# A hybrid decoder layer: queries and keys of heads 1 to 3 projected inside the attention

**Profile.** How to read it: one execution, slowest core, us unless ns; L and a number is a source line. 1 busy time by engine, 2 the same in 40 slices (tenths; PEclk the granted TensorE clock), 3 DMA queues, 4 the chain that set the end, 5 groups by cost and what they waited for, 6 DMA issues and landing times.

```text
span 1112.9 us, 15704 instructions
## 1 busy us (share of the span) xinstructions
PE 1055.9 (95%) x5257; PEld 866.3 (78%) x5257; DVE 861.1 (77%) x1238; ACT 724.7 (65%) x956; POOL 135.9 (12%) x158
## 2 busy tenths in 40 slices
PE   3999999999888899999999999999999999999995
PEld 2888777777667688888888888888888888888872
DVE  5411266661998877768999999999999999999996
ACT  6312366652887622235887888888788888878863
POOL 1000000011000100002151211112121111212010
PEclk8999999999999899999999999999999999999998
DMA  7121111100040374466989999999999999999798
GB/s 244 54 76 39 38 38 38 38 1 1 2 154 1 100 266 152 152 241 272 395 349 409 406 390 380 390 377 386 386 379 387 378 387 382 393 383 376 287 387 313
DMA packets 58793, 273.32 MB, mean 246 GB/s; under 512 B 13088, under 2 KB 23488, under 8 KB 38272
## 3 DMA queue, kind: packets, MB, share of 16 engines
q1 hardware_dynamic: 49264, 255.20, 59.7%
q0 software_dynamic: 9344, 17.06, 4.1%
q10 hardware_dynamic: 144, 0.52, 0.1%
HBM read 255.97 MB, written 33.55 MB: 260 GB/s over the span
## 4 chain that ended last, share of the span: by engine, by line
PE 60%; DVE 4%; DMA 1%; ACT 1%; issue 0%; SPq 0%; DVEq 0%; POOLq 0%; ACTq 0%
PE ps_moe L69 18%; PE ps_moe L71 18%; PE ps_moe L73 18%; PE ps_moe L1495 2%; PE ps_moe L1540 1%; PE ps_moe L1278 1%; DVE w_lo L1460 1%; DVE qkvT L2002 1%; DVE wout_lo L1062 1%; PE ps_moe L1268 1%; DMA y_second<-y_d 0%; DMA y_d<-y_sb,entries 0%; PE ps_moe L1291 0%; PE ps_moe L1261 0%; PE ps_moe L1982 0%
## 5 line engine op out<-in xcount | busy, mean ns | idle before, releaser
L1460 DVE TENSOR_TENSOR w_lo<-qkvT,w_hi 128x1024 fp32r<-128x1024 f32 x192 | 223.9, 1225 | 3.0 <-ACT w_hi L1456 0.6
L1456 ACT ACTIVATE w_hi<-qkvT 128x1024 fp32r<-128x1024 f32 x192 | 192.5, 1057 | 13.3 <-PE ps_moe L73 13.3
L69 PE MATMUL ps_moe<-w_hi,x_hi 128*128 128x512 f32 x520 | 163.6, 396 | 1.2 <-DVE x_lo L1513 1.1
L71 PE MATMUL ps_moe<-w_lo,x_hi 128*128 128x512 f32 x520 | 160.9, 391 | 0.0
L73 PE MATMUL ps_moe<-w_hi,x_lo 128*128 128x512 f32 x520 | 160.4, 390 | 0.0
L1460 DVE TENSOR_TENSOR w_lo<-gate_up,w_hi 128x1024 fp32r<-128x1024 f32 x128 | 148.2, 1226 | 2.1 <-ACT w_hi L1456 0.4
L1456 ACT ACTIVATE w_hi<-gate_up 128x1024 fp32r<-128x1024 f32 x128 | 126.5, 1056 | 4.9 <-PE ps_moe L73 4.9
L73 PEld LDWEIGHTS ps_moe<-w_hi,x_lo 128*128 128x128 f32 x520 | 97.6, 188 | 21.1
L71 PEld LDWEIGHTS ps_moe<-w_lo,x_hi 128*128 128x128 f32 x520 | 97.6, 188 | 21.0
L69 PEld LDWEIGHTS ps_moe<-w_hi,x_hi 128*128 128x128 f32 x520 | 95.1, 188 | 19.5 <-DVE x_lo L1513 1.3
L69 PE MATMUL ps_proj<-hT_hi,k_parts 128*128 128x512 f32 x256 | 84.4, 401 | 1.6 <-DVE hT_lo L356 1.6
(11 more groups left out here) (269 smaller groups left out, 1838.2 us busy)
## 6 DMA issues: line engine op xcount, KB each, us to landing
qkvT<-in_w_exp_gate SPq DMA_DIRECT2D x32, 1024.0 KB, 8.6
qkvT<-in_w_exp_up SPq DMA_DIRECT2D x32, 1024.0 KB, 15.4
gate_up<-in_w_exp_gate SPq DMA_DIRECT2D x32, 1024.0 KB, 8.7
gate_up<-in_w_exp_up SPq DMA_DIRECT2D x32, 1024.0 KB, 15.4
qkvT<-in_w_exp_down SPq DMA_DIRECT2D x16, 2048.0 KB, 15.4
down<-in_w_exp_down SPq DMA_DIRECT2D x16, 2048.0 KB, 15.4
w_raw<-in_w_in SPq DMA_DIRECT2D x10, 1024.0 KB, 5.2
hn_d<-qkvT SPq DMA_DIRECT2D x16, 512.0 KB, 3.7
```

The costliest lines, as they stand in the source:

```text
L69: nc_mm(o, lh, rh[h], start=start, stop=False)
L71: nc_mm(o, lh, rl[h], start=False, stop=False)
L1456: act.activation(two(w_hi, r), raw_unit(u, par), ACT.Copy).then_inc(q.split_high, 1)
L1460: dve.tensor_tensor(two(w_lo, r), raw_unit(u, par), two(w_hi, r).bitcast(F32), ALU.subtract).then_inc(q.split_low, 1)
```

**Old kernel.**

| | before |
|---|---|
| median of 3 runs | 1115.19 us (1112.93 to 1117.44) |
| profiled execution: its span, and the timed run nearest to it | 1112.9 us, 1112.93 us |
| TensorE matmul busy | 1055.9 us (95%) |
| TensorE weight loads busy | 866.3 us (78%) |
| VectorE busy | 861.1 us (77%) |
| ScalarE busy | 724.7 us (65%) |
| HBM read and written | 255.97 MB and 33.55 MB |

**Computes.**

```python
hn = rms_norm(x, mix_norm_w[l])
proj = hn @ w_in[l]                                   # 1024 x 2560
q, k, v, xr, gr = jnp.split(proj, splits, axis=-1)    # 512 columns each
...
att = diff_attention(q, k, v, lam)                    # 4 heads, 2 score maps each
att = rms_norm(att, head_norm_w[l], HEAD_NORM_EPS) * (1.0 - lambda_init)
rnn = rglru_branch(xr, gr, conv_w[l], conv_b[l], w_rgate[l], b_rgate[l],
                   w_igate[l], b_igate[l], lru_lambda[l])
x = x + jnp.concatenate([att, rnn], axis=-1) @ w_out[l]
hn = rms_norm(x, ffn_norm_w[l])
x = x + hier_moe(hn, ...)                             # 4 groups x 8 experts, top 2
...
# diff_attention, for a block of 128 queries:
sc = jnp.einsum('bhcqd,bhckd->bhcqk', q_blk, k).astype(jnp.float32) * scale
bias = jnp.where(dist >= 0, -slopes[:, None, None] * dist.astype(jnp.float32), -jnp.inf)
prob = jax.nn.softmax(sc + bias[None, :, None], axis=-1)
att = prob[:, :, 0] - lam * prob[:, :, 1]
return jnp.einsum('bhqk,bhkd->bhqd', att.astype(v.dtype), v)
...
# rglru_branch: a convolution over 4 positions, two gates, a scan, times gelu(gate)
r = jax.nn.sigmoid(...); i = jax.nn.sigmoid(...)
log_a = -LRU_C * r * jax.nn.softplus(-lru_lambda.astype(jnp.float32))
a = jnp.exp(log_a)
u = jnp.sqrt(-jnp.expm1(2.0 * log_a)) * i * xc.astype(jnp.float32)
```

**Patch.** The 16 tiles become ten: recurrence inputs 0 and 1, gates 0 and 1, recurrence inputs 2 and 3, gates 2 and 3, then the query and the key of head 0 alone. The recurrence begins after the third tile, and the convolution alternates between two buffers; in VectorE's order the convolution of the next tile goes ahead of the recurrence of the last one. The three early score rows move one value tile back. The queries and keys of heads 1 to 3 are projected in the attention: twelve half tiles of 512 tokens, eight chunks of three matmuls each, and four chunks (eight in the first step) are issued behind each row, which lasts to step 22 of 32. A half tile gathers in one PSUM bank (`ps_a`); ScalarE and VectorE take its high and low part from there. The chunks' weights are loaded and split during the attention too. To make room, `attT` and `ps_o` have one buffer instead of two, `prob` three, and the bias two; within a step the product with the values now precedes the transposes. `w_out` goes to a place of its own, after the last chunk, and the first experts' weights no longer wait until it is split.

```diff
...
+FIRST_AT = 2
+def ahead_cols(f):
+    at = (f % 2) * HALF + (f // 2 + 1) * P
+    return slice(at, at + P)
...
-        early = [nc.alloc_sbuf_tensor_at(f"early{n}", [P, 2, SEQ], F32, offset=at)
-                 for n, at in enumerate((nc.sbuf_base, persist["parts_at"] + 2 * SEQ * 4, persist["parts_at"] + 6 * SEQ * 4))]
-        persist["early"] = early
...
-        conv_x, r_sb, i_sb, a_sb, t_sb = tmp
+        conv_x = [tmp[0], qkvT[:, 0]]
+        r_sb, i_sb, a_sb, t_sb = tmp[1:]
+        x_tile, gate_tile = [0, 1, 4, 5], [2, 3, 6, 7]
+        home = {**{n: mixT[:, CT + t] for t, n in enumerate(x_tile)}, **{n: mixT[:, t] for t, n in enumerate(gate_tile)},
+                8: qkvT[:, 4], 9: qkvT[:, 5]}
...
             for c in range(2):
-                load(3 * HALF + c * 2 * P, c + 3, c)
-            with sp.Fori(0, 2) as i:
...
-                    load(i * HALF + c * 2 * P, i * 2 + (c + 5), c)
+                load((3 + c) * HALF + 2 * P, c + 3, c)
+            sp.wait_ge(w_free, 5)
             for c in range(2):
-                load(2 * HALF + c * 2 * P, c + 9, c)
+                sp.dma_start(w_raw[:, 0, :, c * P:(c + 1) * P], w_cols[:, :, c * HALF:c * HALF + P]).then_inc(w_in[0], 16)
+            for c in (1, 0):
+                load(2 * HALF + c * 2 * P, 7 - c, c)
+            sp.dma_start(ahead_raw, w_cols[:, :, ahead_cols(0)]).then_inc(raw_here, 16)
+            sp.wait_ge(low_here, 1)
+            sp.dma_start(ahead_raw, w_cols[:, :, ahead_cols(1)]).then_inc(raw_here, 16)
...
-            for tile in range(8):
-                if tile:
-                    split_high((tile + 1, 16 * ((tile + 1) // 4 + 1)), (tile + 1) % 4)
-                evacuate(tile, mixT[:, tile], tile % 4)
...
-                    if tile < 15:
-                        split_high((tile + 1, 16 * ((tile + 1) // 4 + 1)), (c + 1) % 4)
...
-                        act.wait_ge(conv_ready, CT)
...
-                    if c % 2 == 1:
-                        gates(i, c)
-                    evacuate(tile, qkvT[:, tile - 8], c)
+            act.wait_ge(soft_ready, 1)
+            for tile in range(10):
+                if 0 < tile < 9:
+                    split_high((tile + 1, 64 if tile == 7 else 16 * ((tile + 1) // 4 + 1)), (tile + 1) % 4)
+                if tile == 9:
...
+                    act.wait_ge(conv_ready, CT)
+                    for half, side in V_PIECES:
+                        act.wait_ge(w_in[side], 16 * (5 - 2 * side))
+                        act.activation(wv_hi[:, side, half], w_raw[:, side, half], ACT.Copy).then_inc(w_hi_ready, 1)
+                if tile > 2 and tile % 2 == 1:
+                    gates(tile // 2 - 1)
+                evacuate(tile, home[tile], tile % 4)
...
-                    act.activation(q_parts[:, 0, 0], qkvT[:, 0], ACT.Copy).then_inc(hi_out, 1)
-                    act.activation(k_parts[:, 0, 0], qkvT[:, 4], ACT.Copy).then_inc(hi_out, 1)
+                    act.wait_ge(proj_out, 12)
+                    act.activation(q_parts[:, 0, 0], qkvT[:, 4], ACT.Copy).then_inc(hi_out, 1)
+                    act.activation(k_parts[:, 0, 0], qkvT[:, 5], ACT.Copy).then_inc(hi_out, 1)
...
+                if j == FIRST_AT:
+                    act.wait_ge(raw_here, 16)
+                    act.activation(ahead_first[0], ahead_raw, ACT.Copy).then_inc(high_here, 1)
+                if FIRST_AT <= j < FIRST_AT + EARLY:
+                    r = j - FIRST_AT
...
-            for tile in range(2, 9):
+            for tile in range(2, 10):
                 split_low(tile + 1, tile % 4)
...
-                    if c % 2 == 0:
-                        convolve(i * 2 + c // 2)
-                    else:
-                        recur(i * 2 + c // 2)
...
+                if tile == 3:
+                    convolve(0)
+                elif tile % 2 == 0 and tile > 2:
+                    convolve(tile // 2 - 1)
+                    recur(tile // 2 - 2)
+            for n, (half, side) in enumerate(V_PIECES):
+                dve.wait_ge(w_hi_ready, 11 + n)
+                dve.tensor_tensor(wv_lo[:, side, half], w_raw[:, side, half], wv_hi[:, side, half].bitcast(F32),
+                                  ALU.subtract).then_inc(w_lo_ready, 1)
+            recur(CT - 1)
+            dve.wait_ge(proj_out, 12)
...
+            dve.wait_ge(high_here, 1)
+            dve.tensor_tensor(ahead_first[1], ahead_raw, ahead_first[0].bitcast(F32), ALU.subtract).then_inc(low_here, 1)
...
-            for n in range(3, 9):
+            for n in range(3, 11):
                 tile(n, (n - 1) % 4)
-            with pe.Fori(0, 2) as i:
-                for c in range(4):
-                    tile(i * 4 + (c + 9), c)
-                    if c % 2 == 0:
-                        gates(i * 2 + c // 2)
+                if n % 2 == 1:
+                    gates((n - 3) // 2)
...
-                if 1 <= j <= EARLY:
+                if FIRST_AT <= j < FIRST_AT + EARLY:
...
+AHEAD = 4 * (HEADS - 1)
...
+        hT_hi, hT_lo = persist["hT"]
...
+        attT = qkvT[:, 6]
+        ahead_w = nc.alloc_sbuf_tensor_at("ahead_w", [P, 2, 2, KT, P], F32R, offset=persist["raw_at"])
+        bias_odd = nc.alloc_sbuf_tensor_at("bias_odd", [P, SEQ], F32, offset=persist["free_at"])
+        junk = nc.alloc_sbuf_tensor_at("junk", [P, 2, DH], F32, offset=persist["free_at"] + SEQ * 4)
+        bias = [persist["bias8"][:, :], bias_odd[:, :]]
+        wout_raw = persist["wout_raw"] = nc.alloc_sbuf_tensor_at("wout_raw", [P, KT, D], F32, offset=persist["wout_at"])
...
+        ps_o = ctx.enter_context(nc.psum_tensor("ps_o", [P, HALF], F32))
+        ps_a = ctx.enter_context(nc.psum_tensor("ps_a", [P, HALF], F32))
...
+        def ahead_weight(f):
+            return ahead_first if f == 0 else [ahead_w[:, f % 2, side] for side in range(2)]
+        def ahead_home(g, part):
+            parts = (q_parts, k_parts)[g // 2 % 2]
+            return parts[:, (g // 4 + 1) % 2, part, g % 2 * HALF:(g % 2 + 1) * HALF]
+        def last_of(n):
+            if n == 0:
+                return 0
+            return n // 2 if n % 2 == 0 and n // 2 < AHEAD else None
+        SPLIT_AT = {0: 1, 4: 2, TT: 3, TT + 4: 4, 2 * TT: 5}
...
+            for f in range(2, AHEAD // 2):
+                sp.wait_ge(low_here, f)
+                sp.dma_start(ahead_raw, w_cols[:, :, ahead_cols(f)]).then_inc(raw_here, 16)
...
+            sp.wait_ge(ahead_done, AHEAD)
+            sp.dma_start(wout_raw[:, :, :], io["w_out"][0].rearrange("(k p) n -> p k n", p=P)).then_inc(persist["wout_in"], 16)
...
+                if h > 1:
+                    pool.wait_ge(scores_read, 2 * (h - 1) * TT + 2)
+                pool.tensor_scalar(bias[h % 2], bias[(h - 1) % 2], 2.0 ** (-8.0 / HEADS), 1.0,
                                    ALU.mult, ALU.mult).then_inc(bias_ready, 1)
...
             def emit(h, s):
...
-                    act.wait_ge(pv_done, n + 1)
-                    act.activation(attT[:, e % 2, 0:width[e]], ps_t[:, 0:width[e]], ACT.Copy).then_inc(turned_out, 1)
-                if h == 0 and s in (4, 5):
-                    split(1, s - 4)
-                if s == 7 and h + 2 < HEADS:
...
-                    act.wait_ge(scores_done, h * TT)
-                    split(h + 1, 1)
+                    need(act, pv_done, n)
+                    act.activation(attT[:, 0:width[e]], ps_t[:, 0:width[e]], ACT.Copy).then_inc(turned_out, 1)
...
+                if f := SPLIT_AT.get(step):
+                    act.wait_ge(raw_here, 16 * f + 16)
+                    need(act, ahead_done, 2 * f - 2 if f > 2 else 0)
+                    act.activation(ahead_weight(f)[0], ahead_raw, ACT.Copy).then_inc(high_here, 1)
+                if (g := last_of(step)) is not None:
+                    act.wait_ge(ahead_done, g + 1)
+                    need(act, scores_done, g // 4 * TT)
+                    act.activation(ahead_home(g, 0), ps_a[:, :], ACT.Copy).then_inc(ahead_high, 1)
...
-                if h == 0 and s in (5, 6):
-                    split(1, s - 5)
-                if s in (0, 1) and 0 < h < HEADS - 1:
-                    split(h + 1, s)
...
+                if (g := last_of(step - 1)) is not None:
+                    dve.wait_ge(ahead_high, g + 1)
+                    dve.tensor_tensor(ahead_home(g, 1), ps_a[:, :], ahead_home(g, 0).bitcast(F32),
+                                      ALU.subtract).then_inc(ahead_out, 1)
...
+                if f := SPLIT_AT.get(step):
+                    dve.wait_ge(high_here, f + 1)
+                    dve.tensor_tensor(ahead_weight(f)[1], ahead_raw, ahead_weight(f)[0].bitcast(F32),
+                                      ALU.subtract).then_inc(low_here, 1)
...
-            for free, n in ((turned_out, 1), (pv_done, 2), (out_scaled, 2), (scores_done, EARLY)):
-                pe.sem_inc(free, n)
+            pe.sem_inc(scores_done, EARLY)
+            chunks = [(g, k) for g in range(AHEAD) for k in range(KT)]
...
+            def project_ahead(g, k):
```

(83 more changed lines are left out.)

119 lines of the change are left out of this document (40 added, 79 removed).

**Outcome.** Change in run time: +0.65%.

The changed kernel takes 1122.03 us (median of 4 runs, 1121.59 to 1124.18), the kernel before 1115.47 us beside it (1112.93 to 1117.44): a ratio of 1.0065, with a 95% interval of 1.0049 to 1.0082. The change makes it slower by about 6.6 us. The profiled execution has a span of 1120.3 us, where that of before has 1112.9 us.

The account below looks back on a forecast made before the run. The prediction took TensorE to bound projection and attention, with VectorE pacing the attention's long rows. Its sum, -11.5 + 3.5 - 1.5 + 2 = -7.5 us, gave 1107.5 us, between 1099 and 1119 us.

Parts of the forecast that it names:

- The moved work is neutral: Projection and attention: 288 matmuls of 0.224 us move, the projection loses 64.6 us, the attention gains the same; zero.
- The chunks fill the old waits: Attention: moved chunks fill 11.5 of TensorE's 15.5 us of waits; head 3 keeps about 4 us.
- 3 to 4 us come back, at the half tiles' single bank: Attention: 3 to 4 of 11.5 us return, as the bank must pass ScalarE and VectorE before the next half tile.
- Keeping the clock up gives 1 to 2 us: Attention: the granted clock, down to 0.83 in the 10 us behind waits, stays up; gain 1 to 2 us.
- The late recurrence costs 2 us among the value products: Projection: the last key tile's eviction and the value weights come later relative to TensorE; cost about 2 us.
- The way to slower: Attention: twelve hand-overs at about 2 us, recurrence 5 us more, give +16 us, about 1131 us; slower has 0.15.

**Why the prediction was wrong.**

The forecast was 1107.5 us; the kernel took 1122.0 us.

**The main cause.** The chunks, the pieces in which the moved projection runs, did fill the old waits of the attention, but what was rearranged for them opened new ones, at two places where VectorE must empty a bank before TensorE may go on. TensorE waited 13.4 us there, and the kernel before has neither wait. 5.2 us were for the finished half tile in its only bank: 1.5 at the entry, and 1.83 us at the starts of heads 1 and 2 each, where VectorE took the maxima of the next row first. 8.2 us were for the last value tile in its only bank: 5.1 in heads 0 to 2, where VectorE first did a split of chunk weights that itself stood up to 3.0 us before ScalarE, and 3.1 in head 3, where no split runs. Behind those waits some of the chunk matmuls ran at the lower clock. With nothing changed but the place of these two instructions in VectorE's order, the kernel took 1111.5 us instead of 1122.0 us, 3.8 us less than the kernel before beside it: TensorE's waits in the attention fell from 18.7 to 11.5 us, and the chunk matmuls took 4.0 us less. With the half tile alone ahead of the maxima it took 1115.8 us, with the weight split alone one step later 1119.7 us.

**The moved work is neutral.** Forecast: 64.6 us leave the projection and enter the attention, at 0.224 us for a matmul by their count in 50 us; the starts lie 0.227 us apart, which makes it 65.3 us. Right for the projection, which shrank by 66.8 us and was full before and after (50 us busy of 50). Not for the attention, where the chunks took 73.9 us: 256.6 ns from one matmul to the next, idle time left out, instead of 227. In the kernel with the two instructions moved the clock stayed up beside the chunks, and they still took 69.9 us (242.6 ns each). The matmuls that were in the attention already took 4.7 us less than before, which offsets most of it; the forecast had neither term.

**The chunks fill the old waits.** Right: the waits of TensorE for the maxima fell from 11.4 to 3.3 us, all of them in the head without chunks, and those for the probabilities from 2.4 us to none.

**3 to 4 us come back, at the half tiles' single bank.** This step failed: 13.4 us came back, 5.2 us of them at the half tile. The larger part was not in the sum: the value product had lost its second bank too, and TensorE waited 8.2 us for its scaling, which in heads 0 to 2 stood in VectorE's order behind the weight split. The diff showed both, one bank of `ps_o` and the split at the end of VectorE's step; the sum has no term for either, and none for the place of a new instruction in VectorE's order. By the Trainium skill ("TensorE: Matmul & The Clock Gate", section "Architectural detail: the array is 16× 32×32, not 1× 128×128") VectorE's and ScalarE's queues are strictly first in, first out. The trace agrees: a value tile finished at 225.71 us was scaled at 230.74 us, behind 3.04 us in which VectorE did nothing.

**The room for the chunks is free.** Not said, but taken for granted, and wrong. The kernel before, with no chunk moved, but with one transposed buffer, one bank and the value product ahead of the transposes, took 1128.3 us instead of 1115.4 us; with both banks still 1127.2 us. So it is mainly the order with the single transposed buffer that costs there: the eviction of the transposes comes later on ScalarE, and what stands behind it comes later too. In the changed kernel, two transposed buffers and the old order gave back 4.7 us (1117.3 us), and head 3 took 29.7 us instead of 31.9; SBUF had the room.

**Keeping the clock up gives 1 to 2 us.** The sign was wrong. In the changed kernel the granted clock was 0.89 and 0.78 in the 10 us at the starts of heads 1 and 2, and 0.94 and 0.88 over the next 10; before, it was 0.85 and 0.98 at the start of head 1, and 0.91 and 0.92 in head 3, where the change kept it at 1.00. Added up over these windows, 5.1 us were lost to the lower clock after and 3.4 us before. The values are means of the two levels, 1.2 and 2.4 GHz: chunk matmuls start 0.42 us apart at the one and 0.23 us at the other. The clock fell after a wait of 1.17 us and one of 1.83 us with less than a microsecond of work between at the start of head 1. With the half tile read first, the 1.17 us remained, the clock did not fall, and the chunk matmuls took 4.0 us less.

**The late recurrence costs 2 us among the value products.** It cost nothing that shows: TensorE was busy for 10.00 us in each 10 us from 30 to 200 us, and the stretch up to the last value product shrank by more than the moved work.

**The way to slower.** It was named, 2 us at each of twelve hand-overs and 5 us for the recurrence, as 1131 us. The kind was right, the count was not: TensorE waited for a half tile at three places, 5.2 us in all, and the other 8.2 us lay at the value product.

**The last 1.6 us** of the difference between the two profiles, in the router, do not come from what the change does there: that stretch took 143.0 us in two runs whose router and loads are those of before, and 141.5 us in the kernel before and in one with the change's loads. Their cause stays open.

**What to carry to other kernels.**

When work is moved into the gaps of another stage, write down for each engine of that stage the order in which it meets the new instructions, and put first those that free a bank that TensorE wants next; an instruction that waits for another engine belongs behind them, even on an engine that is busy for only two thirds of the time. Count what was given up to make room, a second buffer or an order, as a change of its own, and time it without the moved work. Where PSUM is full, the order is what is left: by the Trainium skill ("PSUM — Partial Sum Buffer", section "PSUM bank collisions raise a hardware error") accesses of different engines must be guarded by bank, or by bank and group of 32 partitions, and not by address, so that the two column halves of one bank are not two buffers. No run here shows that.

**What the runs showed of the hardware.**

The price of short waits can lie mostly behind them. In the kernel before with one transposed buffer and the transposes last, TensorE's waits in the attention grew by 1.6 us, and its matmuls there, idle time left out, by 7.4 us. In the changed kernel a wait of 1.40 us left the granted clock at 1.00; waits of 1.17 and 1.83 us close together were followed by some 3 us of chunk matmuls 0.42 us apart, where 0.23 us is usual. In the kernel before, 1.57 and 1.93 us were followed by 0.85 at the start of head 1 and by 1.00 at the start of head 2, so the sum of the waits does not tell it. By the Trainium skill ("TensorE: Matmul & The Clock Gate", section "What's actually happening") the gate has a half and a full rate, 1.2 and 2.4 GHz. The two distances agree with that about.

The chunks, which come in small groups between matmuls of other shapes, cost more here than their share of a full stretch. With the granted clock at 1.00, the 288 chunk matmuls started 242.6 ns apart on average, idle time left out, where those of the projection start 227 ns apart: 0.23 us within a group of twelve, 0.31 to 0.32 us behind its first and its last. Why the ends cost more is not shown.
